# Eight of the 48 modulation tiles are summed among the expert dots, and some scaled tiles, squares and low parts come at other places in the order

## The edit

- The modulation tiles 40 to 47 leave the dense part: four of the output stage (AOUT), two of the first step of `swa_step`, and two behind the low parts of V2. SyncE loads them behind the router's weights, into the places of X1 and WL, once the last key product is done (the last of them also after the router's last score product). `late_ada` sums them between the groups of dots, one after each of the first seven groups and a second one after the third group. ScalarE makes a copy of silu(c) at `cb2` for that.
- The first 24 columns of the modulation vector are made at step 8 of `swa_step` instead of 32 at step 3, and columns 40 to 47 after the seventh group of dots.
- At the end of AOUT GpSimd adds the squares of the last two tiles ahead of the low part of the first QG chunk instead of behind it.
- At the end of BOUT ScalarE makes the scaled tiles and squares of features 6 and 7 ahead of the high part of chunk V2+2 instead of behind it.
- The low part of the first key chunk (V2+8) moves up between the modulated tiles. V2+7 and V2+9 are GpSimd's chunks, so VectorE's calls for them did nothing.

```diff
--- before.py
+++ after.py
@@ -95,7 +95,7 @@
 
 
 
-TWO_ADA = (3, 5)
+NDENSE = 5 * KC
 
 
 def key_block(m):
@@ -204,6 +204,9 @@
         plain = nc.alloc_sbuf_tensor_at("plain", [P, RING, CW], F32, offset=nc.lookup_mloc(WH).addr)
         zw = nc.alloc_sbuf_tensor_at("zw", [P, 2, T], F32, offset=nc.lookup_mloc(X1).addr)
         qt = nc.alloc_sbuf_tensor_at("qt", [P, 4, P], F32, offset=nc.lookup_mloc(X1).addr + 2048)
+        ada_more = [nc.alloc_sbuf_tensor_at(f"ada_more{n}", [P, 4, D], F32, offset=nc.lookup_mloc(t).addr)
+                    for n, t in enumerate((X1, WL))]
+        cb2 = at("cb2", 112, [P, D])
         x = at("x", 0, [P, KC, T])
         uR = at("uR", 8, [P, 2, T])
         X2H = at("X2H", 8, [P, KC, T], F32R)
@@ -376,6 +379,10 @@
 
         h_rows = ps[:, 4:6, :]
         y_at = ps[:, 2, 0:T].rearrange("p (k n) -> p k n", k=KC)
+
+        def ada_home(n):
+            k = n - NDENSE
+            return ada_more[0][:, k + 1, :] if k < 3 else ada_more[1][:, k - 3, :] if k < 7 else ada_more[0][:, 0, :]
 
         def wq_home(n):
             if n < KC:
@@ -496,6 +503,12 @@
                 sp.wait_ge(chunk_done, C_K + n - 8 + 1)
                 load_wq(n)
 
+            sp.wait_ge(chunk_done, C_K + NPAIR)
+            for n in range(NDENSE, NMOD):
+                if n == NMOD - 1:
+                    sp.wait_ge(sc_mm, 2)
+                sp.dma_start(ada_home(n), adaT[n]).then_inc(ada_in[n % 2], 16)
+
             sp.wait_ge(out_ready, 1)
             sp.dma_start(out, fo[:, :, :]).then_inc(out_done, 16)
             sp.wait_ge(out_done, 16)
@@ -508,7 +521,7 @@
         def _(act):
             link = Chain(act, act_link)
 
-            ada_loads = iter(range(2, NMOD))
+            ada_loads = iter(range(2, NDENSE))
 
 
             def load_ada():
@@ -628,8 +641,7 @@
                 hi(C_AOUT + 4 + 2 * n, g)
                 if g is not None or n >= 1:
                     aout_after(n - 1, g)
-                load_ada()
-                if up(n, g, 2) in TWO_ADA:
+                if up(n, g, 2) < KC - 2:
                     load_ada()
 
             for n in range(2):
@@ -690,14 +702,15 @@
                 if m == 1:
                     hi(C_QG + 6)
                 if m < 8:
-                    load_ada()
+                    if m > 0:
+                        load_ada()
                     act.wait_ge(gr_ready, up(AG + m + 1, g, 2))
                     if g is not None or m >= 2:
                         act.wait_ge(th_ready, up(m - 1, g, 2))
                     act.activation(th[:, m % 2, :], gr2[:, m % 2, :], ACT.Tanh).then_inc(gate_ready, 1)
                 if 1 <= m <= 8:
                     pt_out(m - 1, g, 3)
-                if m != 7:
+                if m > 0 and m != 7:
                     load_ada()
 
             def steps(eng, step, last=11):
@@ -724,11 +737,12 @@
                 act.activation(tmp[3][:, :], x[:, n, :], ACT.Square,
                                scale=vec[:, V_FG + n:V_FG + n + 1]).then_inc(sq_ready, 1)
 
-            for n in range(KC):
-                if n >= 1:
-                    hi(C_BOUT + 3 + n)
-                    gained_high(n - 1)
+            for n in range(1, KC - 1):
+                hi(C_BOUT + 3 + n)
+                gained_high(n - 1)
+            gained_high(KC - 2)
             gained_high(KC - 1)
+            hi(C_BOUT + 2 + KC)
 
             def x1_high(n0, shifts, kcs=range(KC)):
                 for kc in kcs:
@@ -822,6 +836,9 @@
             own_square(2, xo[:, :, :], xo_ready, 1)
             own_root(2)
 
+            act.wait_ge(ada_used, NDENSE)
+            act.wait_ge(mix_o, 2)
+            act.activation(cb2[:, :], cb[:, :], ACT.Copy).then_inc(cb_ready, 1)
             for h in range(2):
                 act.wait_ge(wq_done, h + 1)
                 act.activation(zw[:, h, :], ps[:, 1 + h, 0:T], ACT.Copy).then_inc(z_ready, 1)
@@ -857,12 +874,13 @@
                 dve.tensor_tensor(part_of(WL, c), raw_of(c), part_of(WH, c).bitcast(F32),
                                   ALU.subtract).then_inc(l_done, 1)
 
-            ada_tiles = iter(range(NMOD))
+            ada_tiles = iter(range(NDENSE))
 
 
             def ada_tile():
-                n = next(ada_tiles)
-
+                n = next(ada_tiles, None)
+                if n is None:
+                    return
                 dve.wait_ge(ada_in[n % 2], 16 * (n // 2 + 1))
                 if n >= 1:
                     dve.wait_ge(ada_used, n)
@@ -1016,8 +1034,7 @@
                                   ALU.add).then_inc(x_ready, 1)
                 if g is not None or n >= 1:
                     aout_low(n - 1, g)
-                ada_tile()
-                if up(n, g, 2) in TWO_ADA:
+                if up(n, g, 2) < KC - 2:
                     ada_tile()
 
             for n in range(2):
@@ -1156,7 +1173,7 @@
                                              in1=gr2[:, k:k + 1, :], op0=ALU.add, op1=ALU.mult).then_inc(th_ready, 1)
                 if 2 <= m <= 9:
                     o_out(m - 2, g)
-                if m < 7:
+                if 0 < m < 7:
                     ada_tile()
                 if m < 8:
                     lo(C_QG + 4 + 2 * m, g)
@@ -1174,11 +1191,11 @@
                     dve.tensor_scalar(tmp[1][:, :], tmp[1][:, :], vec[:, V_BV:V_BV + 1], None, ALU.add).then_inc(vt_ready, 1)
                 if 1 <= m <= 8:
                     soft_sum(m - 1, g, True)
-                if m < 9:
+                if 0 < m < 9:
                     ada_tile()
-                if g is None and m == 3:
-                    dve.wait_ge(ada_used, 32)
-                    link(dve.tensor_tensor(mod[:, 0:32], modT[:, 0:32], vec[:, V_ADAB:V_ADAB + 32], ALU.add))
+                if m == 8:
+                    dve.wait_ge(ada_used, 24)
+                    link(dve.tensor_tensor(mod[:, 0:24], modT[:, 0:24], vec[:, V_ADAB:V_ADAB + 24], ALU.add))
                     link(dve.tensor_scalar(s1, mod[:, 8:16], 1.0, None, ALU.add))
                     link(dve.tensor_tensor(s1, s1, vec[:, V_N1:V_N1 + 8], ALU.mult))
                     link(dve.scalar_tensor_tensor(out=s1, in0=s1, scalar=float(D) ** 0.5, in1=vec[:, V_FG:V_FG + 8],
@@ -1255,16 +1272,12 @@
                 if kc == 4:
                     rms_tokens(1)
                 if kc == 5:
-                    lo(C_V2 + 7)
+                    lo(C_V2 + 8)
 
             modulated(0, s1, mod[:, 0:8], R[:, 0, :], between_tiles)
             dve.tensor_tensor(by_chunk(hq[:, :, :]), own_f,
                               mod[:, 0:8].unsqueeze(2).unsqueeze(3).broadcast_to([P, KC, NT, OWN_C]), ALU.add).then_inc(hq_ready, 1)
-            lo(C_V2 + 8)
-            ada_tile()
-            lo(C_V2 + 9)
             lo(C_V2 + 10)
-            ada_tile()
 
 
             def mix_in(half):
@@ -1394,8 +1407,8 @@
                                      op0=ALU.mult, op1=ALU.add).then_inc(yo_ready, 1)
 
 
-            dve.wait_ge(ada_used, NMOD)
-            link(dve.tensor_tensor(mod[:, 32:48], modT[:, 32:48], vec[:, V_ADAB + 32:V_ADAB + 48], ALU.add))
+            dve.wait_ge(ada_used, NDENSE)
+            link(dve.tensor_tensor(mod[:, 24:40], modT[:, 24:40], vec[:, V_ADAB + 24:V_ADAB + 40], ALU.add))
             link(dve.tensor_scalar(s2, mod[:, 32:40], 1.0, None, ALU.add))
             link(dve.tensor_tensor(s2, s2, vec[:, V_N2:V_N2 + 8], ALU.mult))
             dve.wait_ge(z_turn, 2)
@@ -1409,6 +1422,18 @@
             dve.tensor_tensor(ho[:, :, :], ho[:, :, :], per_feature(mod[:, 24:32]), ALU.add).then_inc(h2_ready, 1)
             dve.wait_ge(c_in, 32)
             dve.tensor_reduce(fold[:, :], ident.rearrange("p (c t) -> p t c", c=4), AX_X, ALU.add).then_inc(fold_ready, 1)
+
+            def late_ada(n):
+
+                if n == NDENSE:
+                    dve.wait_ge(cb_ready, 2)
+                    for slot in range(2):
+                        dve.wait_ge(ada_in[slot], 16 * NMOD // 2)
+                home = ada_home(n)
+                dve.tensor_tensor_reduce(home, home, cb2[:, :], 1.0, 0.0, ALU.mult, ALU.add, st2).then_inc(ada_sum, 1)
+                dve.wait_ge(ada_sum, n + 1)
+                dve.tensor_copy(modT[:, n:n + 1], st2).then_inc(ada_used, 1)
+                dve.wait_ge(ada_used, n + 1)
 
             def top16(rows, firsts, bests, places):
 
@@ -1486,6 +1511,10 @@
                                          dots[:, i:i + 1]).then_inc(dot_done, 1)
                 if i % GROUP == GROUP - 1:
                     weights_of(g)
+                    for n in ((0,), (1,), (2, 3), (4,), (5,), (6,), (7,), ())[g]:
+                        late_ada(NDENSE + n)
+                    if g == NGROUP - 2:
+                        link(dve.tensor_tensor(mod[:, 40:48], modT[:, 40:48], vec[:, V_ADAB + 40:V_ADAB + 48], ALU.add))
 
 
             dve.wait_ge(y_mm, OWN)
@@ -1574,10 +1603,12 @@
                 pool.tensor_tensor(acc, acc, tmp[4][:, :], ALU.add).then_inc(sacc_done, 1)
 
             for n in range(KC):
```

(4 more changed lines are left out.)

## The computation

```python
def reference(x, ...):
    x = first_block(x, ...)      # gated MLP, then windowed attention with shared K and V
    return second_block(x, ...)

def second_block(x, c, ada_w, ada_b, ...):
    mod = silu(c) @ ada_w + ada_b            # (1024) @ (1024 x 6144): 48 tiles of 128 results
    sh1, sc1, g1, sh2, sc2, g2 = split(mod, 6)
    h = rmsnorm(x, norm1_g) * (1.0 + sc1) + sh1
    proj = h @ w_in
    ...                                       # two kinds of gathered attention
    x = x + g1 * y
    h2 = rmsnorm(x, norm2_g) * (1.0 + sc2) + sh2
    x = x + g2 * peer(h2, ...)                # top 16 experts of each of 8 heads, rows of peer_u and peer_v
    return rmsnorm(x, final_g)

def peer(h, wq, subkeys, u_tab, v_tab):
    ...                                       # ids and gates of 128 experts a token
    a = einsum('td,ted->te', h, take(u_tab, ids))
    w = gates * gelu(a)
    return einsum('te,ted->td', w, take(v_tab, ids))
```

## Baseline

| | |
|---|---|
| times, us | 573.33, 577.25, 596.22 (median 577.25) |
| profiled execution: time, span of its slowest core | 575.29, 573.5 |
| spans of the eight cores | 562.3 to 573.5 |
| PE busy | 453.2 us (79%) |
| VectorE (DVE) busy | 407.6 us (71%) |
| ScalarE (ACT) busy | 213.6 us (37%) |
| GpSimd (POOL) busy | 252.7 us (44%) |
| HBM read | 138.29 MB, 241 GB/s over the span |

### Profiler output for the unedited kernel

The page is one execution under the profiler, slowest core; times in us unless marked ns, Lnnn a source line. Parts: engine busy times, 40 slices in busy tenths (PEclk is TensorE's granted clock), DMA queues, the critical chain, the costliest instruction groups (busy, mean ns, idle before and its releaser), DMA issues. The chain is left out here.

```text
span 573.5 us, 9140 instructions; the slowest of 8 cores (562.3 to 573.5 us)
## 1 busy us (share of the span) xinstructions
PE 453.2 (79%) x3458; PEld 390.5 (68%) x3458; DVE 407.6 (71%) x777; ACT 213.6 (37%) x404; POOL 252.7 (44%) x199
## 2 busy tenths in 40 slices
PE   2889979999999986979899996989976305445665
PEld 2789979999999986978798896989833201111112
DVE  2556899999997999688999876895342953344433
ACT  3744434354454445444455576564120110000001
POOL 0300367999995755455234056210000377653520
PEclk9789999999999999799899998989976757777787
DMA  8997977887877878465566578749980299999980
GB/s 182 297 324 229 334 194 254 260 257 266 264 244 249 275 235 280 162 220 197 184 199 209 168 237 258 262 145 320 329 309 1 87 303 321 325 335 314 320 331 17
DMA packets 38923, 139.02 MB, mean 242 GB/s; under 512 B 4704, under 2 KB 5344, under 8 KB 38368
## 3 DMA queue, kind: packets, MB, share of 16 engines
q1 hardware_dynamic: 22032, 78.47, 42.8%
q0 software_dynamic: 9216, 33.56, 17.8%
q10 hardware_dynamic: 7632, 26.41, 14.5%
HBM read 138.29 MB, written 0.13 MB: 241 GB/s over the span
## 5 line engine op out<-in xcount | busy, mean ns | idle before, releaser
L857 DVE TENSOR_TENSOR WL<-raw,WH 128x1024 fp32r<-128x1024 f32 x86 | 123.2, 1438 | 13.2 <-ACT WH L526 13.2
L526 ACT ACTIVATE WH<-raw 128x1024 fp32r<-128x1024 f32 x104 | 106.5, 1052 | 42.1 <-DMA raw<-stream 18.4
L2170 PE MATMUL ps<-v_rows,wd 128*32 128x512 f32 x128 | 52.9, 809 | 61.5 <-DMA v_rows<-peer_v,ids 61.3
L1660 PE MATMUL ps<-X,WH 128*128 128x256 f32 x528 | 98.7, 288 | 1.8 <-DVE WL L857 1.7
L1660 PEld LDWEIGHTS ps<-X,WH 128*128 128x128 f32 x528 | 83.5, 195 | 2.4 <-DVE WL L857 1.5
L2170 PEld LDWEIGHTS ps<-v_rows,wd 128*32 128x32 f32 x128 | 14.0, 137 | 99.7 <-issue 86.3
L1485 DVE CUSTOM_DVE_ANT_0 u_rows<-u_rows,ps 128x1024 f32<-128x1024 f32 x32 | 37.2, 1218 | 56.3 <-DMA u_rows<-peer_u,ids 56.3
L1660 PE MATMUL ps<-X,WL 128*128 128x256 f32 x264 | 75.5, 286 | 0.0
L869 DVE CUSTOM_DVE_ANT_0 ada<-ada,cb 128x1024 f32<-128x1024 f32 x48 | 69.9, 1456 | 5.9 <-DMA ada<-adaT 5.8
L1623 POOL DMA_INDIRECT u_rows<-peer_u,ids x32 | 31.0, 967 | 81.1 <-DVE ids L1453 72.7
L1521 POOL TENSOR_TENSOR WL<-raw,WH 128x1024 fp32r<-128x1024 f32 x18 | 49.1, 2729 | 37.0 <-ACT WH L526 35.8
(11 more groups left out here) (291 smaller groups left out, 1135.3 us busy)
## 6 DMA issues: line engine op xcount, KB each, us to landing
raw<-stream SPq DMA_DIRECT2D x108, 512.0 KB, 5.6
ada<-adaT ACTq DMA_DIRECT2D x47, 512.0 KB, 5.0
side<-stream SPq DMA_DIRECT2D x16, 512.0 KB, 11.1
low_home<-stream SPq DMA_DIRECT2D x8, 512.0 KB, 15.5
plain<-stream SPq DMA_DIRECT2D x4, 512.0 KB, 17.0
x<-xT ACTq DMA_DIRECT2D x2, 512.0 KB, 10.6
raw<-stream SPq DMA_DIRECT2D x4, 256.0 KB, 9.6
ws<-wsT SPq DMA_DIRECT2D x1, 1024.0 KB, 10.3
```

Of the source, the lines that this page charges most:

```text
L526: act.activation(part_of(WH, c), raw_of(c), ACT.Copy).then_inc(h_done, 1)
L857: dve.tensor_tensor(part_of(WL, c), raw_of(c), part_of(WH, c).bitcast(F32), ALU.subtract).then_inc(l_done, 1)
L1660: mm = pe.matmul(out_ap, a(kc), b(kc), start=(first and kc == 0 and i == 0), stop=(last and kc == KC - 1 and i == 2))
L2170: mm = pe.matmul(ps[i % GROUP * OWN:(i % GROUP + 1) * OWN, 6 + b, :], wd[:, i, :], v_rows[:, i % V_RING, b * 512:(b + 1) * 512], start=(i ...
```

## On the chip

Change in run time: -3.1%.

The changed kernel takes 556.32 us (median, 555.63 to 558.25), the one before 576.33 us beside it. The ratio is 0.969, 95% interval 0.964 to 0.975: about 18 us less, where 5 to 6 us had been forecast. The ratios leave out disturbed executions, some per cent longer whatever the kernel, in which the cores of a die show a lower granted clock; so the difference of the two medians, 20 us, isn't the one that counts. The profiled execution took 558.25 us; the eight spans are 544.6 to 556.4 us.

A forecast was written before the change was run, and what follows sets the result against it. PE was taken to set the pace up to the router, the row gathers behind it. Savings of 7 us, against losses of about 1.5 and 0.5 us, gave net 5 to 6 us off 575: 569.5 us, range 563 to 577.

The forecast's parts named there:

- the four places: End of first output, first attention step, end of second output, end of V2: 2, 1, 3 and 1 us less.
- the price of a tile: In the dense part: each modulation tile costs VectorE 1.46 us and a small copy.
- a gain over 2%: Whole kernel: chance 0.14; needs the shorter dense part to remove waits that the prediction doesn't count.
- The end of AOUT, taken as 2 us: End of first output: two tiles leave from ahead of the last scaled tile; 2 us of KV's 5.4 us wait saved.
- The first attention step, taken as 1 us: First rotated query's 2.7 us wait: two tiles leaving and squares no longer held back by GpSimd save 1 us.
- The scaled tiles and squares ahead of the third V2 chunk, taken as 3 us: End of second output: last two scaled tiles stop waiting for a chunk not yet needed; 3 of 4.4 us saved.
- The tail of V2, taken as 1 us: End of V2: two tiles leaving and the earlier key low part save 1 us.
- The objection of 1.5 us: First query chunk: its 2.73 us GpSimd low part starts after the last square and can hold PE about 1.5 us.
- The late sums, taken as 0.5 us: Experts' part: tiles summed among the dots are almost free, but may delay a few gathers, costing 0.5 us.
- the prediction's rival: Experts' part: late sums hold back gather buffers, 14 us, ending near 583 us; unlikely, slower by over 2% 0.04.

## Review

### Why the prediction was wrong in size

The prediction was 569.5 us (range 563 to 577), with PE waits removed in four places and 0.5 us lost in the experts' part. The kernel took 556.3 us, ratio 0.969 (0.964 to 0.975). That VectorE's tiles held PE up in the dense part, and the four places, were right; the size was off by a factor of three. The gains below are read from the start of the same product of PE in each kernel, as medians of the eight cores of one execution: at the last product the changed kernel is 16.4 us ahead. Kernels that still did the same work differed by up to about 2 us in this measure.

**The main cause.** About two thirds of the gain is the tiles that left the end of AOUT and the first attention step. PE gained 8.6 us in the first of these places and 3.3 in the second, 1.2 of them by the order, and that leaves 10.7 of the 16.4 us to the tiles. They stood on VectorE's chain to PE's next input, and were held there by GpSimd. Between 202 and 248 us of the kernel before three tiles took 2.9 to 3.4 us instead of 1.2, since GpSimd's subtraction of a 128x1024 chunk ran beside them: two in the output stage and one in the attention step. With the four tiles put back into AOUT PE was 7.0 us later behind KV; with the two put back into the attention step that step took 3.9 us longer. With all tiles left in place and only GpSimd's subtractions in AOUT cut to 16 columns, the kernel before fell to 0.982 of its time, and PE was 10.0 us ahead behind KV, as with the tiles gone (10.7). That cut frees VectorE's own low parts of the collisions as well, so how much of this is the tiles' and how much the low parts' stays open. With the tiles gone and the old order PE ended 15.7 us ahead, with the new order and all tiles in place 6.0.

**The clock, which the prediction put at nothing.** While PE waited in these places, its granted clock fell. From the first output product to the first query chunk it was 0.88 of full speed on the mean of the eight cores in the kernel before and 1.00 in the changed one. Over the whole way from there to the keys the mean core gained 17.7 us; 11.5 of them are waits that are gone, and 6.2 are saved while PE runs, on the same products at the faster clock. With the tiles back in AOUT the clock there was back at 0.88.

**The steps that failed** are the sizes of two terms of the sum, 2 us for the end of the first output and 1 us for the first attention step: they brought 8.6 and 3.3. Both rest on the price of a tile, for which the prediction took the mean of the 48, 1.46 us. The median is 1.22 us, and a mean above the median says that some are much dearer. The tiles' time in the dense part fell from 68.4 to 51.9 us (means of the eight cores), 2.1 us for each of the eight that left, also because a tile that stayed met GpSimd no more once its neighbours were gone. The prediction had said that a gain over 2% would need waits to go that it did not count; that is what happened, and the clock came on top. (Its own terms add up to 5.0 us less, not 5 to 6, which changes nothing here.)

**The end of AOUT, taken as 2 us**, brought 8.6 us with the order changed as well. The prediction discounted a wait of 5.4 us at KV to 2 and did not count the wait for a low part some 15 us ahead of it, 1.8 to 2.3 us on the eight cores. With VectorE free both went: in the kernel before, a tile at 220.81 us (on one core) held the next low part, the sum for x and the scaled tile 6 in turn. Nothing else filled the time. By the means of the eight cores PE's idle time over this stretch fell from 7.4 to 1.7 us, and the granted clock of 1.00 instead of 0.88 gave another 3.0. The changed order alone took 1.2 us of the 8.6.

**The first attention step, taken as 1 us**, brought 3.3. The 2.7 us wait for the rotated query vanished whole, by the two tiles alone: it was untouched with only the order changed, so the squares on GpSimd, which the prediction named beside the tiles, had no part in it. The rest is the clock: by the means of the cores the stretch is 3.7 us shorter, 2.5 of it idle time and 1.2 the clock.

**The scaled tiles and squares ahead of the third V2 chunk, taken as 3 us**, brought 3.1, with and without the tile change (2.2 by the means: the cores scatter, from 4.4 to 9.6 us for this stretch in the kernel before). Here the reading was right: a wait in the path for a load that nobody needed yet.

**The tail of V2, taken as 1 us**, brought 3.1 ahead of the keys. It comes with the order: only 0.8 us with the tiles alone, and 3.1 with the order alone. No run moves the key's low part by itself, but the trace of one core points to it. In the kernel before, VectorE made it from 379.13 to 380.35 us, and the first key product started at 380.45; in the changed kernel it was done at 358.44, and the first key product, at 361.27, did not wait:

```profile
379.13 1.22 DVE L857 TENSOR_TENSOR WL<-raw,WH 128x1024 fp32r<-128x1024 f32 x1
380.45 0.47 PE L2006 MATMUL ps<-X,WH 128*128 128x256 f32 x2 [1.97 <-ACT vF L741]
```

```profile
357.23 1.21 DVE L874 TENSOR_TENSOR WL<-raw,WH 128x1024 fp32r<-128x1024 f32 x1
```

The profile puts this wait down to ScalarE's copy vF, which ended at 380.38; the first key product waits for an earlier copy and for the low part. The waits of PE around it, before and then after, on the same core:

```profile
PE ps L1947 <- DVE XGL L1205: 4.5, 1, 4.5
PE ps L2006 <- ACT vF L741: 2.0, 1, 2.0
```

```profile
PE ps L1978 <- DVE XGL L1222: 1.8, 2, 1.1
PE ps L2015 <- issue: 1.5, 1, 1.5
```

The 2.0 us wait of the first key product went, and 1.5 us came back one product later, at the queries; in all 2.6 us of the lead were given back between the keys and the router (1.3 by the means of the cores).

**The objection of 1.5 us**, that GpSimd's low part of the first query chunk would hold PE, came in another form. VectorE's own low part now ran beside GpSimd's:

```profile
213.58 0.41 DVE L1033 TENSOR_TENSOR x<-x,ps 128x256 f32<-128x256 f32 x1
...
219.57 3.37 DVE L874 TENSOR_TENSOR WL<-raw,WH 128x1024 fp32r<-128x1024 f32 x1 [0.65 <-ACT WH L539]
222.87 0.15 DVE L1050 TENSOR_SCALAR small<-ps 128x2 f32<-128x2 f32 x1
```

```profile
212.53 1.72 POOL L1603 TENSOR_TENSOR tmp<-tmp 128x256 f32<-128x256 f32 x1
...
219.48 2.38 POOL L1550 TENSOR_TENSOR WL<-raw,WH 128x1024 fp32r<-128x1024 f32 x1
```

It took 3.37 us (219.57), the token mean had to wait behind it (222.87), and PE waited 1.2 us for the root. With that move undone this wait went and 0.4 to 1.5 us of waits at KV came, and PE needed 22.6 us from the first output product to the first query chunk instead of 23.0. So the move gives nothing once the tiles are gone.

**The late sums, taken as 0.5 us**, cost nothing that shows: from the router's first product to the last product it is 132.9 us before and 132.9 after, medians of eight cores. In the runs this part scatters by about 2 us, so 0.5 us can be neither shown nor excluded; the 14 us of the prediction's rival, late sums that hold the gathers back, can be excluded. All eight sums ran in 1.21 to 1.29 us in a stage in which VectorE waits for rows, and their loads ended in what is idle DMA time of the router before.

### What to carry to other kernels

Price a movable piece of work at the place where it stands, by its own duration there, not by the mean of its group: a mean well above the median means that some of them collide. Look which engine runs beside it, and what stands right behind it in program order on the same engine up to the next thing that PE waits for. A wait that VectorE causes alone could be counted in full here when what held it was removed, and the clock that TensorE gets back once it no longer waits came on top: look at the granted clock of the stretch behind a wait. The sums moved into the stage that waits for memory cost nothing that shows, since their loads found a gap.

### What the runs showed of the hardware

In these traces VectorE and GpSimd run operations with two SBUF inputs one after the other, not side by side at half speed, and the one that starts first goes first. A tile that started 0.41 us behind a GpSimd subtraction (220.81 against 220.40) ended 1.09 us after its end, and the GpSimd add that started at 222.95 then took 1.71 instead of 0.73 us. The Trainium skill, SBUF — State Buffer, section "SBUF: two separate sides", describes it as an exclusive lock of a shared port pair that is held for the whole instruction; the trace agrees, with these numbers. In the two kernels 143 tiles took over 1.3 us: each began while a GpSimd operation ran, and each ended 1.08 or 1.09 us after its end. In the kernel before, 54 tiles began ahead of the GpSimd operation beside them, and none of these took over 1.23 us. VectorE's sum of x, which has an input in PSUM, kept its 0.40 to 0.42 us in all 211 cases in which a GpSimd tensor operation was under way for over 0.3 us of it. So a 1.2 us operation can cost VectorE 3.4, and each change of order chooses which operations are hit: the tiles that stayed have a mean of 1.30 us instead of 1.43 (all eight cores), while the mean of VectorE's 86 low parts went from 1.49 to 1.54 us.

PE's granted clock fell where PE had waited. On one core of the kernel before PE was busy for 4.1 of 8 us, and over the next 7 us its granted clock was 0.52, near the 1.2 GHz level; in the changed kernel it was 1.00 in this stretch on all eight cores. With the same 2.7 to 2.9 us of waits, the stretch of the first attention step took 18.2 us on the cores at 1.00, 19.2 to 19.3 at 0.91 and 20.5 to 20.6 at 0.83.
